# Attention on one core: the VectorE order of an item's two halves, and the number of score buffers

### What is the reference?

```python
def banded_attention(q, k, v, window, bias_cols, dist_scale=1, sinks=None):
        ...
        logits = jnp.einsum('bqgrd,bkgd->bgrqk', qblk, kw) * scale + bias
        ...
        lse = jax.nn.logsumexp(logits, axis=-1, keepdims=True)
        p = jnp.exp(logits - lse)[..., :KW]
        out = jnp.einsum('bgrqk,bkgd->bqgrd', p, vw)
...
def nsa_mixer(z, q_gain, k_gains, cmp_pos, cmp_w1, cmp_w2, rel_bias):
    ...
    logits = jnp.einsum('bsgrd,bcgd->bgrsc', q, k_c) * scale
    logits = jnp.where(cmp_ok, logits, NEG)
    e = jnp.exp(logits - jnp.max(logits, axis=-1, keepdims=True)) * cmp_ok
    p_cmp = e / jnp.maximum(jnp.sum(e, axis=-1, keepdims=True), TINY)
    o_cmp = jnp.einsum('bgrsc,bcgd->bsgrd', p_cmp, v_c)
    ...
    out = gate[..., 0:1] * o_cmp + gate[..., 1:2] * o_slc + gate[..., 2:3] * o_win
```

### What was edited?

VectorE's work on an item is split into `dve_first` (bias, maximum, negation) and `dve_second` (reciprocal, gate, scale). `dve_first` of item t runs ahead of `dve_second` of item t-2. The two halves count on two semaphores, `st` and `sb`. The number of score buffers is taken from the list handed in; TensorE turns an item `delay` items after its scores, 4 where there are six buffers and 2 where there are four. `att_a` and `att_c` get six buffers of 512, `att_d` keeps four of 768. There are eight small tiles in place of six.

```diff
--- before.py
+++ after.py
@@ -1794,12 +1794,14 @@
 
 
 
+
             sc, mx, ex, pr = (sem(f"att_{n}") for n in ("scores", "max", "exp", "prob"))
-            tr, pt, av, pair, st = (sem(f"att_{n}") for n in ("turned", "prob_t", "out", "pair", "step"))
+            tr, pt, av, pair, st, sb = (sem(f"att_{n}") for n in ("turned", "prob_t", "out", "pair", "step", "scale_step"))
 
             def __init__(self, scores, pts, small, items, before=None):
                 self.scores, self.pts, self.small, self.items = scores, pts, small, items
-                self.at, at, tt, self.pair_at, self.step_at = before.ends() if before else (0, 0, 0, 0, 0)
+                self.delay = 2 * (len(scores) // 2 - 1)
+                self.at, at, tt, self.pair_at, self.step_at, self.scale_at = before.ends() if before else (0, 0, 0, 0, 0, 0)
                 self.part_at, self.turn_at = [], []
                 for it in items:
                     self.part_at.append(at)
@@ -1818,10 +1820,10 @@
 
                 n = len(self.items)
                 return (self.at + n, self.part_at[n], self.turn_at[n], self.pair_at + len(self.pairs),
-                        self.step_at + sum(sum(self.n_steps(j)) for j in range(n)))
+                        self.count_first(n), self.count_scale(n))
 
             def span(self):
-                return range(0, len(self.items) + 4, 2)
+                return range(0, len(self.items) + self.delay + 2, 2)
 
             def pe_first(self, pe, j):
                 both = [self.items[j]["parts"], self.items[j + 1]["parts"]]
@@ -1846,7 +1848,7 @@
                     pe.wait_ge(self.pt, g - 2)
                     for n4, (c0, n, _) in enumerate(blocks[a:a + 4]):
                         t = pe.e.transpose(banks[3 + g % 3][0:n, 128 * n4:128 * n4 + 128],
-                                           self.scores[j % 4][:, c0:c0 + n], ident)
+                                           self.scores[j % len(self.scores)][:, c0:c0 + n], ident)
                     t.then_inc(self.tr, 1)
 
             def pe_third(self, pe, j):
@@ -1870,8 +1872,8 @@
 
             def act_first(self, act, j):
                 it, m, w = self.items[j], self.small[j % len(self.small)], self.width(j)
-                s_ = self.scores[j % 4][:, 0:w]
-                act.wait_ge(self.st, self.count_first(j))
+                s_ = self.scores[j % len(self.scores)][:, 0:w]
+                act.wait_ge(self.st, self.count_first(j + 1))
                 if it["cmul"] is None and it["sink"] is None:
                     act.e.activation(s_, s_, ACTF.Exp, bias=m[:, 2:3], accum_out=m[:, 3:4]).then_inc(self.ex, 1)
                 elif it["cmul"] is None:
@@ -1898,27 +1900,26 @@
                     act.wait_ge(self.av, self.at + j + 1)
                     act.e.activation(dst[pair], by_tile(banks[6 + pair % 2]), ACTF.Copy).then_inc(self.pair, 1)
 
-            def n_steps(self, j):
-
-                it = self.items[j]
-                to_exp = (len(it["parts"]) == 2) + (it["sink"] is not None) + 1
-                rest = (it["sink"] is not None) + 3 * (it["cmul"] is not None) + 1 + (it["gate"] is not None)
-                return to_exp, rest
-
             def count_first(self, j):
-                return self.step_at + sum(sum(self.n_steps(i)) for i in range(j)) + self.n_steps(j)[0]
+
+                return self.step_at + sum((len(it["parts"]) == 2) + (it["sink"] is not None) + 1 for it in self.items[:j])
+
+            def count_scale(self, j):
+
+                return self.scale_at + sum((it["sink"] is not None) + 3 * (it["cmul"] is not None) + 1
+                                           + (it["gate"] is not None) for it in self.items[:j])
 
             def dve_first(self, dve, j):
                 it, m, w = self.items[j], self.small[j % len(self.small)], self.width(j)
-                sb = self.scores[j % 4]
-                n = [self.step_at + sum(sum(self.n_steps(i)) for i in range(j))]
+                sb = self.scores[j % len(self.scores)]
+                n = [self.count_first(j)]
 
                 def step(t):
                     t.then_inc(self.st, 1)
                     n[0] += 1
 
                 a = 0
-                dve.wait_ge(self.tr, self.turn_at[max(j - 3, 0)])
+                dve.wait_ge(self.tr, self.turn_at[max(j - len(self.scores) + 1, 0)])
                 for p, (prods, bias) in enumerate(it["parts"]):
                     q = self.part_at[j] + p
                     v = sum(x for _, _, x in prods)
@@ -1934,48 +1935,65 @@
                     step(dve.e.tensor_tensor(m[:, 0:1], m[:, 0:1], it["sink"], ALU.max))
                     dve.wait_ge(self.st, n[0])
                 step(dve.e.tensor_scalar(m[:, 2:3], m[:, 0:1], -1.0, None, ALU.mult))
+
+            def dve_second(self, dve, j):
+                it, m, w = self.items[j], self.small[j % len(self.small)], self.width(j)
+                sb = self.scores[j % len(self.scores)]
+                n = [self.count_scale(j)]
+
+                def step(t):
+                    t.then_inc(self.sb, 1)
+                    n[0] += 1
+
                 dve.wait_ge(self.ex, self.at + j + 1)
                 if it["sink"] is not None:
                     step(dve.e.tensor_tensor(m[:, 3:4], m[:, 3:4], m[:, 4:5], ALU.add))
-                    dve.wait_ge(self.st, n[0])
+                    dve.wait_ge(self.sb, n[0])
                 if it["cmul"] is not None:
                     step(dve.e.tensor_tensor(sb[:, 0:w], sb[:, 0:w], it["cmul"], ALU.mult))
-                    dve.wait_ge(self.st, n[0])
+                    dve.wait_ge(self.sb, n[0])
                     step(dve.e.tensor_reduce(m[:, 3:4], sb[:, 0:w], AX, ALU.add))
-                    dve.wait_ge(self.st, n[0])
+                    dve.wait_ge(self.sb, n[0])
                     step(dve.e.tensor_scalar(m[:, 3:4], m[:, 3:4], 1e-30, None, ALU.max))
-                    dve.wait_ge(self.st, n[0])
+                    dve.wait_ge(self.sb, n[0])
                 step(dve.e.reciprocal(m[:, 5:6], m[:, 3:4]))
-                dve.wait_ge(self.st, n[0])
+                dve.wait_ge(self.sb, n[0])
                 if it["gate"] is not None:
                     step(dve.e.tensor_tensor(m[:, 5:6], m[:, 5:6], it["gate"], ALU.mult))
-                    dve.wait_ge(self.st, n[0])
+                    dve.wait_ge(self.sb, n[0])
                 dve.e.tensor_scalar(sb[:, 0:w], sb[:, 0:w], m[:, 5:6], None, ALU.mult).then_inc(self.pr, 1)
 
             def pe(self, pe):
                 for t in self.span():
                     if t < len(self.items):
                         self.pe_first(pe, t)
-                    if 0 <= t - 2 < len(self.items):
-                        self.pe_second(pe, t - 2)
-                        self.pe_second(pe, t - 1)
-                    if 0 <= t - 4:
-                        self.pe_third(pe, t - 4)
+                    if 0 <= t - self.delay < len(self.items):
+                        self.pe_second(pe, t - self.delay)
+                        self.pe_second(pe, t - self.delay + 1)
+                    if 0 <= t - self.delay - 2:
+                        self.pe_third(pe, t - self.delay - 2)
 
             def act(self, act, dst):
                 for t in self.span():
                     if t < len(self.items):
                         self.act_first(act, t)
                         self.act_first(act, t + 1)
-                    if 0 <= t - 2 < len(self.items):
-                        self.act_second(act, t - 2)
-                        self.act_second(act, t - 1)
-                    if 0 <= t - 4:
-                        self.act_third(act, t - 3, dst)
+                    if 0 <= t - self.delay < len(self.items):
+                        self.act_second(act, t - self.delay)
+                        self.act_second(act, t - self.delay + 1)
+                    if 0 <= t - self.delay - 2:
+                        self.act_third(act, t - self.delay - 1, dst)
 
             def dve(self, dve):
-                for j in range(len(self.items)):
-                    self.dve_first(dve, j)
+                for t in range(len(self.items) + 2):
+                    self.dve_item(dve, t)
+
+            def dve_item(self, dve, t):
+
+                if t < len(self.items):
+                    self.dve_first(dve, t)
+                if t > 1:
+                    self.dve_second(dve, t - 2)
 
         def item(parts, blocks, to, sink=None, cmul=None, gate=None, ends=(True, True)):
             return dict(parts=parts, blocks=blocks, to=to, sink=sink, cmul=cmul, gate=gate, ends=ends)
@@ -2023,10 +2041,12 @@
         ta = tiles(4, S)
         ra = alloc(S)
         sc_at = top[0]
+        scores_m = tiles(6, 512)
+        top[0] = sc_at
         scores_a = tiles(4, 768)
         pts_at = top[0]
         pts_a = tiles(4, 768)
-        small_a = tiles(6, 8)
+        small_a = tiles(8, 8)
         oTa = alloc(6 * S).rearrange("p (f t) -> p f t", f=6)
         mark_a = top[0]
```

(11 more changed lines are left out.)

### What did one profiled run look like?

The page is one execution under the profiler, slowest core; times in us unless marked ns, Lnnn a source line. Parts: engine busy times, 40 slices in busy tenths (PEclk is TensorE's granted clock), DMA queues, the critical chain, the costliest instruction groups (busy, mean ns, idle before and its releaser), DMA issues.

```text
span 5181.9 us, 57683 instructions
## 1 busy us (share of the span) xinstructions
PE 4800.7 (93%) x23136; PEld 3759.7 (73%) x23136; DVE 2650.1 (51%) x4869; ACT 2007.7 (39%) x2939; POOL 190.1 (4%) x354
## 2 busy tenths in 40 slices
PE   5998888999988999999999998887999999777999
PEld 3886666778877777788887884466888887534887
DVE  4556545347998666644445433424433433365442
ACT  4566444233346422232224325554323323644331
POOL 0000000000000011100000000000000000000000
PEclk8999999999999999999999999888999999756999
DMA  4112123323448755634442332021333333100332
GB/s 142 56 64 94 63 80 121 101 89 118 138 125 205 214 184 184 186 121 118 119 122 90 97 91 66 27 68 48 98 94 98 97 92 126 50 1 16 96 95 83
DMA packets 269658, 528.24 MB, mean 102 GB/s; under 512 B 149116, under 2 KB 149380, under 8 KB 268752
## 3 DMA queue, kind: packets, MB, share of 16 engines
q1 hardware_dynamic: 109872, 393.37, 24.6%
q0 software_dynamic: 28320, 97.63, 5.8%
q10 hardware_dynamic: 131200, 33.55, 3.0%
HBM read 465.96 MB, written 58.52 MB: 101 GB/s over the span
## 4 chain that ended last, share of the span: by engine, by line
PE 83%; DVE 8%; ACT 5%; issue 3%; DMA 1%; SPq 0%; POOL 0%; DVEq 0%; ACTq 0%; POOLq 0%
PE bank L202 25%; PE bank L204 25%; PE bank L203 25%; DVE arena L1926 1%; PE bank L1297 1%; PE bank L1836 1%; PE bank L1863 1%; ACT arena L1876 1%; DVE arena L1521 1%; PE bank L1848 1%; DVE r L192 1%; PE bank L728 1%; DMA gates_dram<-arena 0%; DVE arena L999 0%; PE bank L1752 0%
## 5 line engine op out<-in xcount | busy, mean ns | idle before, releaser
L202 PE MATMUL bank<-r,r 128*128 128x512 f32 (+2 forms) x5792 | 2275.4, 393 | 63.6 <-DVE r L279 25.5
L204 PE MATMUL bank<-r,r 128*128 128x512 f32 (+2 forms) x5792 | 2262.1, 391 | 0.0
L203 PE MATMUL bank<-r,r 128*128 128x512 f32 (+2 forms) x5792 | 2255.2, 389 | 0.0
L192 DVE TENSOR_TENSOR r<-arena,r 128x1024 fp32r<-128x1024 f32 (+2 forms) x751 | 902.8, 1207 | 1024.2 <-ACT r L182 1023.8
L202 PEld LDWEIGHTS bank<-r,r 128*128 128x128 f32 x5792 | 1099.8, 190 | 315.7 <-issue 52.5
L203 PEld LDWEIGHTS bank<-r,r 128*128 128x128 f32 x5792 | 1099.6, 190 | 240.0 <-issue 6.0
L182 ACT ACTIVATE r<-arena 128x1024 fp32r<-128x1024 f32 (+2 forms) x751 | 776.2, 1040 | 1268.1 <-PE bank L204 1219.8
L204 PEld LDWEIGHTS bank<-r,r 128*128 128x128 f32 x5792 | 1098.2, 190 | 232.1
L1537 DVE SCALAR_TENSOR_TENSOR arena<-bank,arena 128x512 f32<-128x512 f32 x256 | 188.5, 748 | 172.5 <-PE bank L204 172.2
L1848 PE MATMUL bank<-arena 128*128 128x128 f32 (+1 forms) x424 | 112.2, 379 | 121.8 <-DVE arena L1953 80.2
L1848 PEld LDWEIGHTS bank<-arena 128*128 128x128 f32 (+1 forms) x424 | 60.5, 178 | 188.5 <-DVE arena L1953 145.8
(11 more groups left out here) (312 smaller groups left out, 3479.8 us busy)
## 6 DMA issues: line engine op xcount, KB each, us to landing
arena<-in_pu_dram SPq DMA_DIRECT2D x128, 512.0 KB, 3.7
arena<-in_pv_dram SPq DMA_DIRECT2D x128, 512.0 KB, 3.7
arena<-in_wf_dram SPq DMA_DIRECT2D x64, 512.0 KB, 3.7
gates_dram<-arena ACTq DMA_DIRECT2D x8, 4096.0 KB, 24.2
arena<-gates_dram POOLq DMA_DIRECT2D x128, 256.0 KB, 3.0
arena<-in_ada_w_dram SPq DMA_DIRECT2D x48, 512.0 KB, 4.5
arena<-in_f1g_dram SPq DMA_DIRECT2D x44, 512.0 KB, 3.6
arena<-in_f1u_dram SPq DMA_DIRECT2D x44, 512.0 KB, 3.6
```

The costliest lines, as they stand in the source:

```text
L192: dve.e.tensor_tensor(lo[:, 0:w], raws[n % NRAW][:, 0:w], hi[:, 0:w].bitcast(F32), ALU.subtract).then_inc(s_lo, 1)
L202: pe.e.matmul(o, l[0], r[0], start=start, stop=False)
L203: pe.e.matmul(o, l[0], r[1], start=False, stop=False)
L204: return pe.e.matmul(o, l[1], r[0], start=False, stop=stop)
```

### How fast was the old version?

| | before |
|---|---|
| median of 3 runs | 5182.38 us (5178.26 to 5186.74) |
| the profiled execution's own time | 5183.75 us |
| its span | 5181.9 us |
| TensorE matmul (PE) busy | 4800.7 us, 93% |
| VectorE (DVE) busy | 2650.1 us, 51% |
| ScalarE (ACT) busy | 2007.7 us, 39% |
| line 1848, turns of probabilities: busy, idle just before | 112.2 us, 121.8 us (79 times, 80.2 us, until VectorE's line 1953) |
| VectorE line 1948 waiting for the exponential of line 1876 | 86.7 us, 112 times |
| ScalarE line 1876 waiting for VectorE's line 1936 | 180.0 us, 111 times |

### What was expected?

The prediction took a round trip with VectorE's exponential wait to bound the attentions, TensorE next. Terms 50 + 8 + 2, less about 5 for fills, gave 55 us saved: 5128 us, 5098 to 5158 in 8 cases of 10.

### Did it help?

Run time went down by 2.4%.

The kernel takes 5059.05 us (median of 4 runs, 5054.48 to 5065.34) against 5183.25 us of the kernel before in the same comparison (5178.26 to 5186.74): a ratio of 0.9762, 95% interval 0.9745 to 0.9779, so 124 us less. The forecast was 5128 us (5098 to 5158): the way was right, the gain more than twice as large as forecast.

A forecast was written before the change was run, and what follows sets the result against it.

The forecast's parts named there:

- the pace is a round trip, and the wait for the exponential goes almost whole: In the attentions: a round trip, not a busy engine, sets the pace; VectorE's 38.9 us wait in 160 goes almost whole.
- TensorE becomes the next limit, at the busy time that it has now: In att_c TensorE, busy 82.4 of 120 us, still needs about 110 of 160 us, and some issue gaps stay.
- VectorE waits 0.51 us an item, and 0.43 of it is won, about 50 us in `att_c`: At att_c's reciprocal: 33 of 160 us credited, 0.43 us an item; 45 to 55 us for 128 items.
- the forecast's own floor: In att_c: TensorE needs about 110 of the 160 us if nothing but its wait is taken.
- `att_a` gives 8 us: In att_a: TensorE is busy 16.1 of 20 us, so at most a fifth of about 60 us goes, 8 us.
- `att_d`, which keeps four buffers, gives 0 to 5 us: In att_d: two exponential waits less per pair shorten a loop ending in ScalarE's copies by 0 to 5 us.
- longer fills cost 5 us: At the head and tail: longer fills take about 5 us off the gain.
- The strongest way to the other side: att_d's scaled row waits behind a maximum, six-buffer runs save nothing, fills and tails cost 10 us: 5192 us; slower, chance 0.03.

### Why the gain was more than twice the forecast

**The main cause.** The attentions ran at the pace of VectorE's chain through each item: maximum, wait for ScalarE's exponential, scale, next item. The change takes the wait out of that chain. In the last and longest of the three runs of items (`att_c`, 128 items) VectorE stood still for exponentials for 85.0 of 276.2 us; after the change for none, and the run takes 193.5 us. The balance of VectorE closes in each run of items (`att_a` is the first, 32 items; `att_d` the second, 16 items, which keeps four buffers). In `att_c`: 85.0 us of waits gone, 10.5 us less busy (166.18 to 155.67), 14.1 us more wait for scores, together 81.4 of the measured 82.7 us. In `att_a`: 23.1 + 2.4 - 5.1 = 20.4 of 21.1 us. In `att_d`: 17.5 + 1.3 - 5.6 = 13.2 of 14.4 us. Such a balance proves no cause by itself, since TensorE's closes as well: in `att_c` it is 37.5 us less busy and waits 45.2 us less at the turns (82.3 to 37.1), together 82.7. What tells the two apart is runs. More distance and room for TensorE left the time as it was while VectorE's waits stayed, and a higher clock by matmuls of no use left `att_c` as it was; both are told below.

**Neither half of the change brings this.** With six buffers and turns four items after the scores, but the old VectorE order, the kernel took 5183.9 us, as before (5182.5), and VectorE's waits for the exponential were the same 46.1 us at the reciprocal. With the new VectorE order alone it took 5268.8 us, 86 us more than before: VectorE then waited 185.0 us for scores and TensorE 146.1 us for scaled rows in `att_c` (362.2 us). Together they give 124 us. The room alone does nothing: with the new order and six buffers, but turns after two items, it took 5274.2 us. And the loss at a distance of two comes from the scaled row standing behind the newest maximum: with the two halves swapped, in the same four buffers, the kernel took 5150.4 us. In that run too VectorE no longer waited for exponentials in `att_c` (0.2 us), and still the run took 274.2 us. So taking the wait out is needed, and not enough without the distance.

**Step: the pace is a round trip, and the wait for the exponential goes almost whole.** Right, and shown as above.

**Step: TensorE becomes the next limit, at the busy time that it has now.** This step failed, and over the kernel it cost the forecast most. The forecast took TensorE's busy time (82.4 of 120 us in `att_c`, 16.1 of 20 us in `att_a`) as work that could not shrink. But the clock granted in those rows of `att_c` was 0.61 to 0.71 of full speed, a mean of its two levels of 1.2 and 2.4 GHz, and low because TensorE was idle so often. When the waits went, the clock of `att_c` rose to 0.78 and TensorE's busy time on the same matmuls fell from 193.8 to 156.3 us; in `att_a` 0.81 became 1.00 and 53.9 us became 41.2, so that the whole run now takes 46.5 us, less than TensorE was busy in it before. The forecast named a higher clock and did not count it. Filler matmuls in TensorE's idle time of the kernel before show which way the cause runs: the clock of `att_c` rose from 0.60 to 0.88 and the run took 275.3 us in place of 276.2. The clock alone gave nothing there; it follows the idleness. But it had to rise for the whole of the VectorE wait to be cashed in: 193.8 us of matmuls at the old clock would not fit, with their gaps, into 193.5 us. That last sentence is an estimate; a changed kernel at the old clock wasn't run.

By the Trainium skill ("TensorE: Matmul & The Clock Gate", "What's actually happening") the throttled clock is the default, and activity is what lifts it. The traces agree: work of no use raised 0.60 to 0.88. The Trainium skill's page "Perfetto Trace Analysis" ("Identifying the Most-Contended Engine") warns that a matmul's busy share is no good measure of how close TensorE is to its roofline. The reason that it gives, that pipelined instructions look smaller in the trace, is not the one seen here. Here 70% busy (193.8 of 276.2 us) was read at a clock of 0.60, and the same matmuls took 156.3 us at 0.78.

**Step: VectorE waits 0.51 us an item, and 0.43 of it is won, about 50 us in `att_c`.** This failed as well, and in `att_c` by more than the step before. The 0.51 us is the wait at the reciprocal alone, 38.9 us, over all 76 items of the stretch that was read. Only 52 of them wait there; the 24 items with 31 keys wait earlier, at the product of line 1942:

```profile
L1942 DVE TENSOR_TENSOR arena<-arena 128x31 f32<-128x31 f32 x24 | 4.6, 193 | 9.3 <-ACT arena L1881 9.3
```

The sink items, which the forecast gave the same wait, have a longer one, 26.4 us over 32. In all VectorE waited 85.0 us over 128 items, 0.66 each, where 0.51 makes 65.5: 19.5 us too few. From 65.5 the forecast went down to 50 for TensorE and its gaps, 15.5 us, where the run won all but 2.3 of its 85.0. That is the other 13.2 of the 33 us by which `att_c` beat the forecast. By the forecast's own floor, 110 of 160 us, 50 could have gone, more than the wait it had counted; so in `att_c` the floor and the gaps only trimmed the credit, while in `att_a` the floor set it.

**Step: `att_a` gives 8 us.** It gave 21.1. TensorE's 16.1 of 20 us was taken as a floor, at most a fifth of the time, and the measured gain is VectorE's wait (23.1 us) less a little.

**Step: `att_d`, which keeps four buffers, gives 0 to 5 us.** It gave 14.4. VectorE waited 17.5 us there for exponentials, and most of it came back. At the same distance of two the new order cost 86 and 17 us in the other two runs of items, and here it gained. Which of VectorE's halves goes first makes little difference here (82.9 us, and 84.0 swapped). The waits show a difference: in `att_d` the two engines already took turns before (VectorE waited 41.9 us for scores, 47.5 after), so there was no overlap to lose, while in `att_c` VectorE had waited only 8.3 us for scores. That this is the reason was read from the waits and not tried by itself.

**Step: longer fills cost 5 us.** No such loss can be seen: in `att_c` the first matmul with V starts 8.3 us after the first scores, in place of 10.1, and the balance above leaves nothing for a longer tail. Instead 7.9 us lie outside the three runs of items. The first 29 us behind `att_d` had a granted clock of 0.94 before and 1.00 after, the first 35 us behind `att_c` 0.88 and 1.00. But this much also differs by itself from one execution to another (last section), so it is not shown to come from the change.

**The sum.** The profiled executions differ by 126.1 us and the forecast added up to 55. The 71 us between them are 33 in `att_c`, 13 in `att_a`, 12 in `att_d`, 5 for fills that cost nothing, and 8 outside. TensorE's busy time taken as a floor has 26 of them (13 in `att_c`, 13 in `att_a`), the wait read from one line 19.5.

**The strongest way to the other side.** The forecast's case for slower put a scaled row behind a maximum that needs new scores, but placed it in the four-buffer `att_d` and gave it no price of its own (its 10 us were for fills and tails). The mechanism is real, and worth 86 us in `att_c` when that run has a distance of two; the distance of four is what keeps the changed kernel clear of it.

### What carries over to other kernels?

When an engine's queue alternates two halves of work, ask of each entry what it newly stands behind: moving a later maximum ahead of a scale hides one wait, but makes the consumer of the scale wait for the producer of the maximum; here a longer distance in the consumer's own order broke that loop. Such a pair of edits has to be priced together, since here one alone gave 0 and the other +86 us. And do not take TensorE's busy time as a floor where the granted clock is below one: price the stage by all of the limiting engine's own waits, on every line where a kind of item can have one (here three lines, and one of them held only 46.1 of the 85.0 us), and rescale TensorE's work to the clock that it will have when it is no longer idle.

### What did the runs show of the hardware?

VectorE became 10.5 us less busy in `att_c` with the same 896 instructions. The timeline of the kernel after shows where: between the two halves of a step there is no wait, and the next operation, on another item's numbers, starts before the one ahead of it has ended.

```profile
4590.67 0.15 DVE L1937 TENSOR_SCALAR arena<-arena 128x1 f32<-128x1 f32 x1
4590.74 0.15 DVE L1959 RECIPROCAL arena<-arena 128x1 f32<-128x1 f32 x1
```

The reciprocal starts 0.07 us after an operation that lasts 0.15 us. Where an operation waits for the one ahead of it on the same engine, the starts are 0.19 to 0.20 us apart (the reciprocal at 4702.09 us of the kernel before, the gate's product at 4702.29). So mixing two items' small operations also hides part of their time. By these rows that is 0.15 - 0.07 = 0.08 us an item, an estimate; times 128 it makes 10.2 of the 10.5 us.

Stretches that the change does not touch differ by some us from one profiled execution to another. In the eight traces, with the same work ahead of them, the three runs of items begin at 3276.7 to 3284.1 us. The projections from `att_d` to `att_c` took either 911.7 to 913.0 us or 915.9 to 917.4, and behind `att_c` 415.0 to 417.5 are left. The short ones mostly start at a higher clock (1.00 in the first 28 us behind `att_d` in four of five, 0.88 to 0.94 in the three long ones). But that does not follow how busy TensorE was kept in the attention ahead. With the new VectorE order and four buffers `att_c` had a clock of only 0.53, and 415.1 us were left behind it, as after the change (0.78 and 415.0); the kernel before had 0.60 and 417.4. With the halves swapped `att_d` had 0.74, more than the 0.71 of the kernel after, and the projections behind it took 917.4 us. So it is not shown that a busier TensorE in an attention makes the projections behind it faster.

The filler made the kernel before 15 us faster as a whole, which was not expected. Of 20 us between the two profiled spans, 8.5 lie in the three runs of items, 7.5 in the projections between and behind them, and 4.0 ahead of the first one, where the two kernels do not differ. The spread above is of the size of the last two, and they stay unexplained.
